# Query and key norms of the second block computed by rows with transfers, and an earlier-sums order in the last feed-forward

### What is the reference?

```python
def rms_norm(x, g):
    xf = x.astype(jnp.float32)
    y = xf * lax.rsqrt(jnp.mean(xf * xf, axis=-1, keepdims=True) + RMS_EPS)
    return (y * g.astype(jnp.float32)).astype(x.dtype)

def token_mixer(h, w_in, ...):
    qa, ka, va, qm, km, vm, og, ig, fg = jnp.split(h @ w_in, cuts, axis=-1)
    qa = rms_norm(qa.reshape(B, S, N_ATTN_HEADS, ATTN_HEAD_DIM), q_norm_g) * ATTN_SCALE
    ka = rms_norm(ka.reshape(B, S, N_ATTN_HEADS, ATTN_HEAD_DIM), k_norm_g)
    attn = dilated_attention(qa, ka, va).reshape(B, S, ATTN_WIDTH_2)
    ...

def swiglu(h, w_gate, w_up, w_down):
    return (jax.nn.silu(h @ w_gate) * (h @ w_up)) @ w_down
```

### What was edited?

`qk_sums` now takes four tiles at once: it is called after t = 4 (queries) and t = 8 (keys) with 32 columns of the head mask as the standing operand and a whole row of 512 squares as the moving one, and writes four bands of 32 rows of one bank, 16 equal rows for each head. VectorE and ScalarE work out the inverse roots on 128x512 rather than 128x32. SyncE then spreads them with 32 transfers of 16 rows for the queries, issued behind the load of weight block 6, and 32 for the keys, behind the load of block 7. The transposes and the copies that fed them are gone, and VectorE multiplies four tiles in a row once all 32 transfers have landed. In the feed-forward, the raw copies for block 25 move on ScalarE from ahead of the eviction of block 23's second tile to behind the high part of block 24's second column half, and on VectorE the first sums of block 25's results go ahead of the weight sums of block 26.

```diff
@@ -38,6 +38,7 @@
 LAYER_BLOCKS = B_MLP + 8 * CHUNKS
 
 C_QA, C_KA, C_VA, C_IF, C_QM, C_KM, C_VM, C_OG, C_OUT, C_FF = 0, 2, 4, 6, 7, 9, 11, 13, 15, 19
+QN_ROWS, QN_SAME, QN_BLOCKS = 32, 16, (6, 7)
 HEAD2_SLOTS = [t for t in range(2 * C_IF, 2 * C_OUT) if t != 2 * C_IF + 1]
 F_ROW, LOW_ROW = 32, 64
 IF_ROWS = LOW_ROW + F_ROW + MH
...
@@ -442,6 +443,8 @@
 
             return w[:, slot, :].rearrange("p (k c) -> p k c", k=KT)[:, HK * kh:HK * (kh + 1), u * P:(u + 1) * P]
 
+        qn_rows = (iq[:, 0, :], iq[:, 1, :], ik[:, 0, :])
+
         def in_bank(b):
             return ps[b][:, :].rearrange("p (k c) -> p k c", k=HK)
 
@@ -498,6 +501,17 @@
                         in_tile, in_group = other_half(r, e, half_)
                         sync.dma_start(in_group, in_tile).then_inc(gathered, 16)
 
+            def spread_inverses(e):
+
+                sync.wait_ge(qn_inverse, e + 1)
+                if e:
+                    sync.wait_ge(qk_normed, AT)
+                for i in range(AT):
+                    for to in range(0, P, QN_SAME):
+                        row = QN_ROWS * i + QN_SAME * (to // HD)
+                        sync.dma_start(g[to:to + QN_SAME, AT + i, :], qn_rows[2][row:row + QN_SAME, :]
+                                       ).then_inc(qn_spread, 16)
+
             for n in range(2, BLOCKS):
                 sync.wait_ge(w_lo_ready, 4 * (n - 1))
                 if n - 2 in FAST_BLOCKS:
@@ -507,6 +521,8 @@
                 if 0 <= l < LAYERS:
                     for r in [r for r, slot in enumerate(ROPE_SLOT) if slot // 2 == j]:
                         gather(l, r)
+                if n - LAYERS * LAYER_BLOCKS in QN_BLOCKS:
+                    spread_inverses(QN_BLOCKS.index(n - LAYERS * LAYER_BLOCKS))
             for n in range(KT):
                 sync.wait_ge(x_final, n + 1)
                 sync.dma_start(out[n * P:(n + 1) * P, :], x[:, n, :]).then_inc(stored, 16)
@@ -977,26 +993,15 @@
                             last.then_inc(tile_done, 1)
                 shift_rows(s, 1)
 
-            def qk_sums(r):
-
-                pe.wait_ge(qn_sq, r + 1)
-                if r == AT:
+            def qk_sums(e):
+
+                pe.wait_ge(qn_sq, AT * (e + 1))
+                if e:
                     pe.wait_ge(qn_ms, 1)
-                c = 8 * (r % AT)
-                for tt in range(TT):
-                    last = nc.tensor.matmul(ps[6][:, c + 2 * tt:c + 2 * tt + 2], g[:, r % 2, tt * P:(tt + 1) * P],
-                                            half[:, 0:P:HD], start=True, stop=True)
+                for i in range(AT):
+                    last = nc.tensor.matmul(ps[6][QN_ROWS * i:QN_ROWS * (i + 1), :], half[:, HD - QN_SAME:HD + QN_SAME],
+                                            g[:, i, :], start=True, stop=True)
                 last.then_inc(qn_ss, 1)
-
-            def qk_turn(r):
-
-                pe.wait_ge(qn_spread, r + 1)
-                if r >= 2:
-                    pe.wait_ge(qk_normed, r - 1)
-                for tt in range(TT):
-                    last = nc.tensor.transpose(ps[4 + r % 2][:, tt * P:(tt + 1) * P],
-                                               g[:, 2 + r % AT, tt * P:(tt + 1) * P], ident)
-                last.then_inc(qn_turned, 1)
 
             def a_turns():
 
@@ -1050,12 +1055,8 @@
                             gate_rows(t, s)
                     elif j > 1:
                         tile(L, t + u, s, KT, u * P, a_hi, a_lo, low)
-                    for r in {3: (0, 1), 4: (2, 3)}.get(t + u, (t + u - 1,) if 5 <= t + u <= 8 else ()):
-                        qk_sums(r)
-                    for first in (AT + 1, 2 * AT + 1):
-                        if t + u - first in (0, 1):
-                            for e in range(2):
-                                qk_turn(first - AT - 1 + 2 * (t + u - first) + e)
+                    if t + u in (AT, 2 * AT):
+                        qk_sums((t + u) // AT - 1)
                     pair, part = divmod(HEAD2_SLOTS.index(t + u), 4) if t + u in HEAD2_SLOTS else (-1, 0)
                     if part == 0 and 1 <= pair <= AT:
                         if pair == 1:
@@ -1570,15 +1571,16 @@
                             nc.scalar.activation(q[:, i, :], g[:, 6 + i, :], ACT.Identity, bias=shift_sum[:, i:i + 1])
                         act.drain()
                     if 0 < j < C_VA:
-                        act.wait_ge(qn_ss, t - 1)
+                        if t >= AT:
+                            act.wait_ge(qn_ss, 1)
                         dst = q[:, t, :] if t < AT else k[:, t - AT, :]
                         if t >= 2:
                             nc.scalar.activation(dst, ps[b][:, :], ACT.Copy)
-                            nc.scalar.activation(g[:, t % 2, :], ps[b][:, :], ACT.Square).then_inc(qn_sq, 1)
+                            nc.scalar.activation(g[:, t % AT, :], ps[b][:, :], ACT.Square).then_inc(qn_sq, 1)
                             act.drain().then_inc(bank_free[b], 1)
                     if t in (AT, 2 * AT):
                         act.wait_ge(qn_ms, t // AT)
-                        nc.scalar.activation(qcol[:, 1, :], qcol[:, 0, :], ACT.Sqrt).then_inc(qn_root, 1)
+                        nc.scalar.activation(qn_rows[1], qn_rows[0], ACT.Sqrt).then_inc(qn_root, 1)
                     if j in (C_VA + 1, C_VM + 1):
                         first = C_VA if j < C_IF else C_VM
                         for tt in (2 * u, 2 * u + 1):
@@ -1709,6 +1711,7 @@
                 sum_high(L, FF, 0, 0)
                 act.wait_ge(s_sum, fast_nth(L, 0, 4, 6))
                 column_high(f, 1).then_inc(late_hi, 1)
+                raw_copies(L, 1, f + 1)
                 x_sum_high(L, FF, 2)
                 sum_high(L, FF, 0, 2)
                 x_sum_high(L, FF, 3)
@@ -1718,7 +1721,7 @@
                 _, kind, hid, b, nt = feed_forward()[j - C_FF]
                 t = T_FF + 2 * (j - C_FF)
                 act.wait_ge(tile_done, nth(L, LAYER_TILES, t + u))
-                if j + 2 in FAST and u == (j not in FAST):
+                if j + 2 in FAST and j + 2 != FAST[1] and u == (j not in FAST):
                     raw_copies(L, FAST.index(j + 2), j + 2)
                 if j == C_FF:
                     act.wait_ge(gate_scaled, u + 1)
@@ -2281,23 +2284,23 @@
                 nc.vector.scalar_tensor_tensor(x[:, n, :], x[:, n, :], sp[:, SP_GFIN + n:SP_GFIN + n + 1], ps[4][:, :],
                                                ALU.mult, ALU.mult)
 
-            def qk_columns(e):
-
-                dve.wait_ge(qn_ss, AT * (e + 1))
-                nc.vector.tensor_scalar(qcol[:, 0, :], ps[6][:, 0:32], 1.0 / HD, EPS, ALU.mult, ALU.add).then_inc(qn_ms, 1)
+            def qk_inverse(e):
+
+                mean, root_, inverse = qn_rows
+                dve.wait_ge(qn_ss, e + 1)
+                nc.vector.tensor_scalar(mean, ps[6][:, :], 1.0 / HD, EPS, ALU.mult, ALU.add).then_inc(qn_ms, 1)
                 dve.wait_ge(qn_root, e + 1)
-                refine(qcol[:, 2, :], qcol[:, 1, :], qcol[:, 0, :], qcol[:, 1, :])
-                dve.drain()
-                for r in range(AT):
-                    nc.vector.tensor_copy(g[:, 2 + r, :].rearrange("p (t c) -> p t c", t=2 * TT),
-                                          qcol[:, 2, 8 * r:8 * r + 8].unsqueeze(2).to_broadcast([P, 2 * TT, HD])
-                                          ).then_inc(qn_spread, 1)
-
-            def qk_norm(r):
-                dst, gain = (q[:, r, :], SP_QG) if r < AT else (k[:, r - AT, :], SP_KG)
-                dve.wait_ge(qn_turned, r + 1)
-                nc.vector.scalar_tensor_tensor(dst, dst, sp[:, gain:gain + 1], ps[4 + r % 2][:, :], ALU.mult, ALU.mult
-                                               ).then_inc(qk_normed, 1)
+                if e:
+                    dve.wait_ge(qn_spread, 16 * AT * (P // QN_SAME))
+                refine(inverse, root_, mean, root_, qn_inverse)
+
+            def qk_norms(e):
+
+                dve.wait_ge(qn_spread, 16 * AT * (P // QN_SAME) * (e + 1))
+                for i in range(AT):
+                    dst, gain = ((q, SP_QG), (k, SP_KG))[e]
+                    nc.vector.scalar_tensor_tensor(dst[:, i, :], dst[:, i, :], sp[:, gain:gain + 1], g[:, AT + i, :],
+                                                   ALU.mult, ALU.mult).then_inc(qk_normed, 1)
 
             def m_gaps(h):
 
@@ -2312,12 +2315,9 @@
                     t = 2 * j + u
                     b = t % 4
                     if t in (AT, 2 * AT):
-                        qk_columns(t // AT - 1)
-                    for first in (AT + 1, 2 * AT + 1):
-                        if t - first in (0, 1):
-                            for e in range(2):
-                                qk_norm(first - AT - 1 + 2 * (t - first) + e)
-                            dve.drain()
+                        qk_inverse(t // AT - 1)
+                        qk_norms(t // AT - 1)
+                        dve.drain()
                     if j == C_IF:
```

(6 more changed lines are left out.)

### Where does the old version spend its time?

The page is one execution under the profiler, slowest core; times in us unless marked ns, Lnnn a source line. Parts: engine busy times, 40 slices in busy tenths (PEclk is TensorE's granted clock), DMA queues, the critical chain, the costliest instruction groups (busy, mean ns, idle before and its releaser), DMA issues.

```text
span 2029.7 us, 29825 instructions
## 1 busy us (share of the span) xinstructions
PE 2024.5 (100%) x10888; PEld 1711.7 (84%) x10888; DVE 1222.9 (60%) x2144; ACT 894.0 (44%) x1361; POOL 1033.8 (51%) x770
## 2 busy tenths in 40 slices
PE   9999999999999999999999999999999999999999
PEld 7788778889899877877788899898877788989898
DVE  5677336576757637854366767567445478647363
ACT  5124353536445422144445355364446544536352
POOL 5454335476564754543354765557333334656554
PEclk9999999999999999999999999999999999999999
DMA  6322212343543343221223344422221213233223
GB/s 223 107 102 85 83 63 97 122 161 110 187 145 125 105 130 102 98 89 63 83 97 136 135 156 152 167 104 99 88 100 64 82 42 104 84 104 105 104 105 104
DMA packets 37492, 223.99 MB, mean 110 GB/s; under 512 B 6012, under 2 KB 6524, under 8 KB 11744
## 3 DMA queue, kind: packets, MB, share of 16 engines
q1 hardware_dynamic: 31424, 193.48, 27.6%
q10 hardware_dynamic: 5920, 28.55, 4.1%
HBM read 215.59 MB, written 2.10 MB: 107 GB/s over the span
## 4 chain that ended last, share of the span: by engine, by line
PE 98%; DVE 1%; DMA 0%; DVEq 0%; ACT 0%; issue 0%; SPq 0%; ACTq 0%
PE ps L607 18%; PE ps L609 18%; PE ps L608 18%; PE ps L764 6%; PE ps L766 6%; PE ps L765 6%; PE ps L624 3%; PE ps L625 3%; PE ps L626 3%; PE ps L692 2%; PE ps L656 1%; PE ps L657 1%; PE ps L658 1%; PE ps L713 1%; PE ps L702 1%; PE ps L734 0%
## 5 line engine op out<-in xcount | busy, mean ns | idle before, releaser
L520 POOL TENSOR_TENSOR w_lo<-w_raw,w_hi 128x512 fp32r<-128x512 f32 x540 | 726.3, 1376 | 770.6 <-ACT w_hi L1197 760.4
L1197 ACT ACTIVATE w_hi<-w_raw 128x2048 fp32r<-128x2048 f32 x134 | 256.1, 1911 | 382.8 <-PE ps L609 289.0
L607 PE MATMUL ps<-a_hi,w_hi 128*128 128x512 f32 (+1 forms) x880 | 349.2, 397 | 0.0
L609 PE MATMUL ps<-a_hi,w_lo 128*128 128x512 f32 (+1 forms) x880 | 343.2, 390 | 0.0
L608 PE MATMUL ps<-a_lo,w_hi 128*128 128x512 f32 (+1 forms) x880 | 342.8, 390 | 0.0
L539 POOL TENSOR_TENSOR w_lo<-w_raw,w_hi 128x512 fp32r<-128x512 f32 x164 | 214.3, 1329 | 161.1 <-ACT w_hi L1324 161.1
L609 PE MATMUL ps<-b_hi,w_lo 128*128 128x512 f32 x612 | 238.1, 389 | 0.0
L608 PE MATMUL ps<-b_lo,w_hi 128*128 128x512 f32 x612 | 238.1, 389 | 0.0
L607 PE MATMUL ps<-b_hi,w_hi 128*128 128x512 f32 x612 | 238.1, 389 | 0.0
L607 PEld LDWEIGHTS ps<-a_hi,w_hi 128*128 128x128 f32 (+1 forms) x880 | 164.4, 187 | 47.1 <-issue 9.7
L609 PEld LDWEIGHTS ps<-a_hi,w_lo 128*128 128x128 f32 (+1 forms) x880 | 164.4, 187 | 36.3
(11 more groups left out here) (406 smaller groups left out, 4534.3 us busy)
## 6 DMA issues: line engine op xcount, KB each, us to landing
w_raw<-in_weights SPq DMA_DIRECT2D x176, 1024.0 KB, 4.9
v<-in_ada ACTq DMA_DIRECT2D x24, 1024.0 KB, 5.0
out<-x SPq DMA_DIRECT2D x8, 256.0 KB, 2.0
x<-in_x_in SPq DMA_DIRECT2D x3, 512.0 KB, 7.3
w_raw<-in_weights SPq DMA_DIRECT2D x4, 256.0 KB, 5.8
yc<-in_c_rows ACTq DMA_DIRECT2D x2, 512.0 KB, 3.2
bias<-in_mult_bias ACTq DMA_DIRECT2D x1, 640.0 KB
x<-in_x_in SPq DMA_DIRECT2D x2, 256.0 KB, 4.6
```

The costliest lines, as they stand in the source:

```text
L520: nc.gpsimd.tensor_tensor(w_lo[:, s, piece], w_raw[:, s, piece], f32(w_hi[:, s, piece]), ALU.subtract).then_inc(w_lo_ready, 1)
L607: nc.tensor.matmul(o, wh, hi(kt), start=kt == 0, stop=False)
L609: last = nc.tensor.matmul(o, wl, hi(kt), start=False, stop=kt == depth - 1)
L1197: nc.scalar.activation(w_hi[:, n % 2, :], w_raw[:, n % 2, :], ACT.Copy).then_inc(w_hi_ready, 1)
```

### How long did it take before?

| | |
|---|---|
| median of three runs | 2031.3 us |
| the profiled execution, time / span | 2031.48 us / 2029.7 us |
| TensorE (PE) busy | 2024.5 us, 100% of the span |
| TensorE weight load (PEld) busy | 1711.7 us, 84% |
| VectorE (DVE) busy | 1222.9 us, 60% |
| ScalarE (ACT) busy | 894.0 us, 44% |
| GpSimd (POOL) busy | 1033.8 us, 51% |
| chain of work that ended last, by engine | PE 98%, DVE 1%, the rest under 0.5% each |
| granted TensorE clock, all 40 slices | 9 (90% or more of full speed) |
| SyncE's main DMA queue | 31424 packets, 193.48 MB, 27.6% of 16 engines' span |

### What was expected?

SyncE's serial issuing of two batches of thirty-two transfers, holding back the first scores, was taken to set the time: 2031.3 + 15.8 - 1.0 = 2046.1 us, said as 2046.5 us for a lower clock, range 2039.5 to 2052.

### Did it help?

New time over old: 1.0125, so slower.

The changed kernel took 2057.0 us (median; 2056.7 to 2057.4), the kernel before 2031.4 us beside it. The ratio is 1.0125 with a 95% interval of 1.0113 to 1.0138: 25.6 us slower. The forecast was 2046.5 us with a range of 2039.5 to 2052.0; the direction was right, the size too small.

A forecast was written before the change was run, and what follows sets the result against it.

The forecast's parts named there:

- the issuing of transfers decides, and not TensorE's work: Norms: SyncE issues two batches of thirty-two transfers in series, 18.6 us each, outweighing TensorE's savings; slower by over 0.2%: 0.90.
- one transfer follows another after 0.58 us and 32 take 18.6 us: SyncE's norm transfers: a 32 KB one holds it 0.55 us, the next begins after 0.58 us; thirty-two make 18.6 us, twice.
- the query norms end near 1477 and the keys' inverse near 1484: Before the scores: query issuing ends near 1472, query norms near 1477; VectorE then finishes the keys' inverse near 1484.
- the scores start 15.8 us later: First scores: they need the second batch, multiplied by 1507.5, against a start at 1491.7 before, so 15.8 us later.
- the landing: Norm transfers: each batch needs 2.0 us to land after issuing ends, from near 1472 and from 1502.6.
- the lower clock adds "a little": After TensorE's idle stretch ahead of the scores: a lower clock might add a little, taking 2046.1 to 2046.5 us.
- the new order in the feed-forward gives back 1.0 us: Feed-forward: the new order takes away waits like the one of 0.33 us at 1735.65, worth 1.0 us.
- three waits of 0.33 us: Feed-forward: three waits like the one of 0.33 us at 1735.65 go, worth 1.0 us.
- TensorE alone would save some 8 us: Norm sums: on TensorE's work alone, dropped tile sums and transposes against two groups of four 512-wide products save some 8 us.

The follow-up runs named there:

- the kernel where no long wait arose: The changed kernel with each batch of inverses moved by 4 transfers of 128 rows instead of 32 of 16, spreading to the right rows left out: 2025.1 us, ratio 0.9970.

### Why was the prediction right in its direction and wrong in its size?

The main cause of the 25.6 us is that SyncE issues the 64 small transfers of the norms one after another, one each 0.63 us: two batches of 21.3 and 20.3 us stand ahead of the first scores, which started 21.7 us later than before. With the same bytes in 8 transfers the kernel took 2025.1 us, 31.9 us less than the changed kernel and 6.3 us less than the one before.

- That the issuing of transfers decides, and not TensorE's work. Right. In the changed kernel TensorE waited 24.2 us for the key norms. While the second batch was issued the DMA engines were busy 0.21 of the time, so it was not their load. The Trainium skill ("DMA: Bandwidth & Descriptors", section "Issuing engines are not separate DMA queues" and the rules for kernel authors) says that spreading transfers over several issuing engines saves only the sequencer's issue time, which is usually small beside the transfer. Here that time was the limit: each of the 32 KB transfers held SyncE 0.59 us, and the last one of a batch landed 2.0 us after its issue began. Issuing from a second engine wasn't tried.
- That one transfer follows another after 0.58 us and 32 take 18.6 us. Too small: the interval was 0.63 us, with a single one of 1.7 us, and the batches took 21.3 and 20.3 us, 4.5 us more together. In the trace of before, the next transfer began 0.58 us after one of 16 rows, but the two of 8 rows behind it took 1.31 us, and all three went by in 1.94 us, 0.65 us each. The forecast took the shortest distance in that stretch and not its mean. Why the same shape took 0.63 us in a row of 32 was not tested.
- That the query norms end near 1477 and the keys' inverse near 1484. They ended at 1479.3 and 1488.8. Besides the longer batch, the first batch began at 1453.9 and not at 1453, and the arithmetic took 9.4 us instead of 7: two of its steps took 1.34 us for 0.43 and 1.62 us for 0.69 while GpSimd was making low parts. GpSimd was at work just then because ScalarE's root for the keys, waiting 20.2 us for VectorE, had held the high parts that GpSimd needs. The transfers landed 2.0 us after the last issue, but this runs from the start of that issue; the forecast counted it from the end.
- That the scores start 15.8 us later. This is the term that was mis-sized most: it was 21.7 us. The two batches make 4.5 us of the difference, the arithmetic between them 2.4 us and the later first issue 0.9 us; the landing counted too long, twice, and rounding up took back about 1.9 us.
- That the lower clock adds "a little", 0.4 us in the forecast time. It added 2.1 us: the granted clock was 0.50 (1.2 GHz) when work came back, and the first group of scores took 2.08 us instead of 1.06. In the kernel where no long wait arose the clock stayed at 1.00 and that group took 1.06 us.
- That the new order in the feed-forward gives back 1.0 us. Wrong: alone it took 2032.6 us against 2031.4 us, which leaves no room for a gain of 1.0 us and points to a loss. The forecast counted three waits of 0.33 us, where the trace of before has two in the feed-forward, 0.6 us together. One of them went, but TensorE then stood 0.8 us for the sums of the moving operand, and these products started at 1740.4 us as against 1740.2 before, so that nothing was gained. And moving the first sums of a block's results ahead of the next block's weight sums made VectorE wait for a copy of ScalarE, which with an earlier delay of 0.7 us started the weight sums 2.0 us later, and gave TensorE a wait of 0.9 us. Only the waits that would go had been counted, not what stands behind the moved step.
- That TensorE alone would save some 8 us. Right: with the wait away the first scores started 7.8 us earlier than before. The four wide products of a batch, each on a band of 32 rows of the result, took 1.1 us together.

The errors sum up: 21.7 - 15.8 = 5.9 us for the scores, 2.1 - 0.4 = 1.7 us for the clock, 1.2 + 1.0 = 2.2 us for the feed-forward, together 9.8 of the 10.5 us between forecast and result. Some 0.7 us is left; the new order in the feed-forward made 1.2 us on the kernel before and 2.0 us beside the changed norms, which is a difference of that size.

### What carries over to other kernels?

Work that is taken off a full engine and given to transfers is paid for by the engine that issues them. For small transfers like these, 32 KB each, count the transfers and not the bytes, and multiply by the mean period that the trace shows over a whole row of them, not by the shortest distance between two. Then ask which in-order engine waits for the last of them and what stands behind it; here one batch, a stretch of arithmetic and a second batch lay in series ahead of one consumer. When a step is moved forward on an in-order engine, look up when its own inputs are ready, since everything behind it is held as long. And when a small wait is to go, look whether the next input is ready any earlier; otherwise the wait only moves.

### What did the runs show of the hardware that had not been expected?

- Four products of 512 columns with 32 columns of standing operand each, written to four bands of 32 rows of one bank, took 1.07 us together (1439.38 to 1440.45 in the changed kernel). In the chain of the kernel before, one product of 128x512 with a full standing operand of 128 columns took 0.86 us, so four of them would take some 3.4 us, an estimate. So the four ran largely beside one another.
- Two of VectorE's steps on 128x512 in SBUF took two to three times as long while GpSimd was at work. The timeline of VectorE in the changed kernel, the keys' inverse (start us, us, line, operation, count):

```profile
1484.24 1.46 DVE L1757 TENSOR_TENSOR iqk<-iqk 128x512 f32<-128x512 f32 x2
1485.78 1.34 DVE L1783 TENSOR_SCALAR iqk<-iqk 128x512 f32<-128x512 f32 x1
1487.20 1.62 DVE L1757 TENSOR_TENSOR iqk<-iqk 128x512 f32<-128x512 f32 x1
```

and that of GpSimd in the same stretch:

```profile
1485.43 5.74 POOL L536 TENSOR_TENSOR w_lo<-w_raw,w_hi 128x512 fp32r<-128x512 f32 x4 [1.90 <-ACT w_hi L1198]
```

For the queries' inverse, with GpSimd idle but for the last 0.5 us, the same two steps had taken 0.43 and 0.69 us. Not every step that meets GpSimd's work is longer: the second of the two in the first row overlaps it by 0.3 us and took 0.69 us. GpSimd's four pieces, too, took 5.74 us here, and 5.0 to 5.4 us elsewhere in this part of the trace. The Trainium skill ("GPSIMD Engine Reference", section "1. Specifications") says that GpSimd shares its SBUF interfaces with VectorE and contends with those of its instructions that run in a 2-port mode or have two inputs there; the trace agrees, the step of 1.62 us having two inputs in SBUF.
